# One-hot gate products of an expert layer in visits of four groups instead of two

## The diff under test

Four groups stand in each visit in place of two, at chunks 27, 71, 115 and so on: eight visits a layer. There are four buffers of one-hots; two of the `hot_row` buffers lie in the `gate` region, at KiB 52 and 54 of it. DVE makes the groups of a visit one after the other some nine chunks apart, the last at the distance that the first of a pair had; ACT's thresholds go by four.

```diff
-FIRST_PAIR = 7
-GROUP_AT = tuple(FIRST_PAIR + (n - n % 2) * HOT_SLABS * KB // GROUPS for n in range(GROUPS))
+FIRST_FOUR = 27
+EACH = HOT_SLABS * KB // GROUPS
+GROUP_AT = tuple(FIRST_FOUR + (n - n % 4) * EACH for n in range(GROUPS))
...
-HOTS = 2
+HOTS = 4
...
-        hot_rows_2 = [at(f"hot_row{i}", x_at + 2048 + i * 2048, [P, 2, PARTS, P, 2], FP16) for i in range(HOTS)]
+        hot_rows_2 = [at(f"hot_row{i}", x_at + 4096 + i * 2048, [P, 2, PARTS, P, 2], FP16) for i in range(HOTS // 2)]
...
+        hot_rows_2 += [tmp(f"hot_row{i}", 48 + 2 * i, [P, 2, PARTS, P, 2], FP16) for i in range(HOTS // 2, HOTS)]
...
-                    while n < GROUPS and GROUP_AT[n] + 1.4 + n % 2 * 1.3 < KB * (m + 1):
+                    while n < GROUPS and GROUP_AT[n] + 1.4 + n % 4 * 1.3 < KB * (m + 1):
                         gate_out(n)
                         n += 1
                     half_of(HOT_AT + m // RING * RING, 0, m % RING)
-                    while n < GROUPS and GROUP_AT[n] + 1.4 + n % 2 * 1.3 < KB * (m + 1) + 4.2:
+                    while n < GROUPS and GROUP_AT[n] + 1.4 + n % 4 * 1.3 < KB * (m + 1) + 4.2:
...
                 hot_rows(0)
                 next_lo()
-                hot_rows(1)
-                n = 2
+                n = 1
                 for m in range(HOT_SLABS):
-                    while n < GROUPS and GROUP_AT[n] + n % 2 * 3 < KB * m + 10:
+                    while n < GROUPS and GROUP_AT[n] - (3 - n % 4) * (EACH - 2) < KB * m + 10:
                         hot_rows(n)
                         n += 1
                     next_lo()
```

## What the kernel has to compute

```python
def block(xb):
    q = (xb @ w_pq).reshape(PEER_BLOCK, P_HEADS, 2, P_HALF)
    sc = jnp.einsum('thpc,hpkc->thpk', q, sub_keys)
    sv, si = lax.top_k(sc, TOPK)
    cand = (sv[..., 0, :, None] + sv[..., 1, None, :]).reshape(PEER_BLOCK, P_HEADS, TOPK * TOPK)
    cid = (si[..., 0, :, None] * N_KEYS + si[..., 1, None, :]).reshape(PEER_BLOCK, P_HEADS, TOPK * TOPK)
    fv, fi = lax.top_k(cand, TOPK)
    eid = jnp.take_along_axis(cid, fi, axis=-1)
    g = jax.nn.softmax(fv.astype(jnp.float32), axis=-1).astype(xb.dtype)
    ue = jnp.take(u_experts, eid, axis=0)
    ve = jnp.take(v_experts, eid, axis=0)
    a = jax.nn.gelu(jnp.einsum('thkd,td->thk', ue, xb), approximate=False)
    return jnp.einsum('thk,thkd->td', g * a, ve)
```

## Baseline

| what | before |
|---|---|
| time, median of 3 | 2049.43 us |
| profiled execution, its own time | 2049.61 us |
| its span | 2047.9 us |
| PE busy | 2021.5 us (99%) |
| DVE busy | 1585.5 us (77%) |
| ACT busy | 1230.3 us (60%) |
| `hot_row` x `hot_col` products (L1795) | 512, in 32 visits |
| PE's weight loads idle just before those ("issue") | 5.1 us over 32 visits |
| DVE `row_is`, `hot_col`, `hot_row`, from 525 to 756 us | mean 424, 423 and 2 x 420 ns a group |
| ACT copy of a group to `gate` (L822) | mean 593 ns |

### Profiler output for the unedited kernel

The page is one execution under the profiler, slowest core; times in us unless marked ns, Lnnn a source line. Parts: engine busy times, 40 slices in busy tenths (PEclk is TensorE's granted clock), DMA queues, the critical chain, the costliest instruction groups (busy, mean ns, idle before and its releaser), DMA issues.

```text
span 2047.9 us, 37662 instructions
## 1 busy us (share of the span) xinstructions
PE 2021.5 (99%) x11034; PEld 1731.2 (85%) x11034; DVE 1585.5 (77%) x3025; ACT 1230.3 (60%) x1901; POOL 823.8 (40%) x633
## 2 busy tenths in 40 slices
PE   8999999999999999999999999999999999999998
PEld 7888888888888888888888888888888887888886
DVE  7786769999887677676788858799988867777766
ACT  6545557788666555544565545577876655555443
POOL 3020114777874344332230201056777744333332
PEclk9999999999999999999999999999999999999999
DMA  6458467888878977877663775678888788888773
GB/s 230 151 195 297 166 197 210 220 233 209 239 202 255 311 262 261 282 263 241 209 195 126 238 293 164 197 212 214 236 224 227 212 259 301 260 262 287 257 243 124
DMA packets 215720, 469.19 MB, mean 229 GB/s; under 512 B 56880, under 2 KB 122416, under 8 KB 210512
## 3 DMA queue, kind: packets, MB, share of 16 engines
q1 hardware_dynamic: 173520, 430.06, 65.1%
q0 software_dynamic: 42112, 38.03, 9.2%
HBM read 414.38 MB, written 53.61 MB: 229 GB/s over the span
## 4 chain that ended last, share of the span: by engine, by line
PE 75%; DVE 14%; ACT 5%; issue 3%; DMA 2%; SPq 0%; ACTq 0%; DVEq 0%; POOL 0%; POOLq 0%
PE ps L1820 33%; PE ps L1434 22%; PE ps L1435 11%; DVE w_lo L909 5%; PE ps L1713 2%; ACT w_hi L781 2%; PE ps L1795 1%; DVE h_out L1174 1%; DMA raw<-slabs 1%; PE ps L1428 1%; DVE pick L1291 1%; ACT h_out L777 1%; PE ps L1842 1%; PE ps L1772 1%; PE ps L1695 1%
## 5 line engine op out<-in xcount | busy, mean ns | idle before, releaser
L909 DVE TENSOR_TENSOR w_lo<-raw,w_hi 128x1024 fp32r<-128x1024 f32 x674 | 839.2, 1245 | 294.3 <-ACT w_hi L854 190.0
L1434 PE MATMUL ps<-act,w_hi 128*128 128x512 f32 x2784 | 991.7, 400 | 8.0 <-ACT h_out L787 7.4
L1435 PE MATMUL ps<-act,w_lo 128*128 128x256 f32 x2784 | 779.7, 280 | 0.0
L1434 PEld LDWEIGHTS ps<-act,w_hi 128*128 128x128 f32 x2784 | 523.1, 188 | 133.1 <-ACT h_out L787 6.5
L1820 PE MATMUL ps<-w_hi,act 128*128 128x512 f32 x1936 | 596.9, 389 | 1.7 <-DVE act L1353 1.7
L544 POOL DMA_INDIRECT g_spread<-g_flat,place_u x256 | 470.9, 1840 | 279.6 <-DVE g_flat L1220 149.2
L1435 PEld LDWEIGHTS ps<-act,w_lo 128*128 128x128 f32 x2784 | 526.3, 189 | 0.3
L854 ACT ACTIVATE w_hi<-raw 128x1024 fp32r<-128x1024 f32 x248 | 263.2, 1061 | 317.6 <-PE ps L1820 317.5
L1820 PEld LDWEIGHTS ps<-w_hi,act 128*128 128x128 f32 x1936 | 363.5, 188 | 77.9 <-issue 2.1
L571 POOL TENSOR_TENSOR h_in<-h_in,gate 128x256 f32<-128x256 f32 x250 | 240.2, 962 | 432.0 <-DMA h_in<-h_park 431.8
L1820 PE MATMUL ps<-w_lo,act 128*128 128x512 f32 x968 | 376.6, 389 | 0.0
(11 more groups left out here) (276 smaller groups left out, 1843.9 us busy)
## 6 DMA issues: line engine op xcount, KB each, us to landing
raw<-slabs SPq DMA_DIRECT2D x680, 512.0 KB
h_park<-h_out SPq DMA_DIRECT2D x256, 128.0 KB
h_in<-h_park SPq DMA_DIRECT2D x250, 128.0 KB, 4.0
g_spread<-zeros POOLq DMA_DIRECT2D x16, 1024.0 KB, 6.1
gate<-g_spread POOLq DMA_DIRECT2D x16, 1024.0 KB, 7.0
g_spread<-g_flat,place_u POOLq DMA_INDIRECT x256
memT<-mem POOLq DMA_DIRECT2D x2, 1024.0 KB, 7.6
skT<-sub_keys POOLq DMA_DIRECT2D x2, 1024.0 KB, 6.1
```

What stands on the lines that cost most here:

```text
L909: nc.vector.tensor_tensor(w_lo[:, j].rearrange("p k c -> p (k c)"), raw[:, j, :], w_hi[:, j].rearrange("p k c -> p (k c)").bitcast(FP32), ...
L1434: nc.tensor.matmul(ps[:, j, :], w_hi[:, j, k, :], a[:, :, k, :], start=(k == 0), stop=False)
L1435: return nc.tensor.matmul(ps[:, j, hi * T:hi * T + T], w_lo[:, j, k, :], a[:, hi, k, :], start=False, stop=(k == KB - 1))
```

## Measured

New time over old: 1.0024, so close to no change.

The change makes the kernel slower: 2054.13 us median of 20 runs against 2049.03 us for before, ratio 1.0024 with a 95% interval of 1.0017 to 1.0032, which is 5 us. The spread is wider too. The 20 runs of before lie between 2047.00 and 2050.39 us, those of after between 2047.35 and 2061.89 us. The profiled run of after took 2050.35 us, so it shows a mild case.

What follows compares the result with a forecast made beforehand. PE was taken to bound the kernel where the change acts; 16 visits fewer at about 0.1 us of seam give 1.6 us, hence 2047.8 us, between 2045.0 and 2050.2 us.

Steps and rivals of the forecast that it cites:

- The time moves only by what PE itself does, or if another engine starts to be late.: 525 to 545 us: PE busy 20.00 of 20 us at full clock, DVE with 2.2 us to spare, ACT 5.3 us.
- the spreading of the groups: DVE makes a visit's groups nine chunks apart, not in a pair, some 1.6 us each; four buffers let them be made ahead.
- The seam: PE's loss around a visit beyond its sixteen products: about 0.1 us, 1.6 us gained by 16 visits fewer; at most 2.6 us.
- The pace of the chunks: PE's time per chunk, 0.36 or 0.34 us by place, cause unknown; a 0.004 us shift over 704 chunks gives 2.8 us either way.
- The way to slower: A visit needing four groups comes late on DVE; 0.4 us of waiting at each of 16 visits gives 2054 us.
- The copies to the gate, four in a row: Four copies cost ACT 2.4 us in a row against a PE visit of about 1.9 us; the ring of four slabs has room.

## Looking back

### Why the prediction was wrong

Forecast was 2047.8 us, between 2045.0 and 2050.2 us, 1.6 us faster by half as many seams between one-hot products and slabs on PE. Measured was 2054.13 us against 2049.03 us, 5 us slower, an outcome that the prediction gave a chance of 0.08.

**The main cause.** GpSimd's scatter of the gate ended 9 to 13 us later (656.4 and 1670.4 us against 643.0 and 1661.5 us), because with the one-hots made one group at a time more of its instructions started just behind the start of one of VectorE's `w_lo` subtractions: such an instruction takes 2.52 us in place of 1.55 us, and 20 and 19 of the last 54 in the two layers were held up like that, where 9 and 12 had been. GpSimd reads the gate back only after the scatter, waits for it, and only then makes the first operand of the value stage. In the kernel before, this read-back was issued 26.4 and 19.3 us before PE got to the value stage, with the change 14.1 and 13.1 us in one profile and 13.8 and 9.3 us in another. From 9.5 us down, four places in three kernels, PE lost 6.3 to 8.1 us; from 13 us up it lost at most 2.5 us. In a run of the changed kernel that took 2053.05 us PE stood still for 3.6 us there and lost 6.3 us in all; where it waited 4 us, in the kernel with only the one-hots made singly, it lost 2.8 us more at a granted clock of 0.57 and 0.75. With the one-hots made in pairs again and all else of the change in place the kernel took 2048.37 us (1.0002 of before); with the visits of two put back and the one-hots made singly it took 2052.34 us (1.0020). With the scatter shortened by an eighth the changed kernel took 2045.82 us. With the kernel before and nothing but a read-back held until 663.6 and 1683.8 us it took 2062.24 us.

**"The time moves only by what PE itself does, or if another engine starts to be late."** The rule was right, and the step that failed was the list of engines behind it. The prediction looked at VectorE and ScalarE, whose programs the diff changes, and saw in the spreading of the groups only a matter of buffers. It didn't look at GpSimd, whose program the diff leaves alone but which is held up by instructions of VectorE, and whose chain ends in the next stage; this cost stood at nothing in its sum and measured 5 us. Its row was on the page before: 470.9 us of scatter instructions, 1840 ns in the mean, where the shortest take 1548 ns.

**The seam: 0.1 us a visit, 1.6 us in all.** Right in kind, too large (its own rows give 0.97 - 0.88 = 0.09 us): 0.06 us a merged visit by the distances between the neighbouring products, 1.0 us in all.

**The pace of the chunks: up to 2.8 us either way.** The average went from 0.3502 to 0.3534 us in the first layer's stage, 1.1 us, and from 0.3471 to 0.3468 us in the second's. So about all of the seam's gain was lost to it: the stage with the visits took 277.1 us over the two layers in both kernels. With the one-hots made in pairs again the average was 0.3473 us in both layers. So it was with the scatter shortened, where PE, VectorE and ScalarE run the very programs of the change; making the one-hots singly therefore doesn't bring the slow pace by itself, and its cause stays open.

**The way to slower: a visit that waits for VectorE, 0.4 us each time, 2054 us.** It didn't come: in both profiles of the change PE waits for no one-hot. That its figure is the measured median is chance. (A group costs VectorE 1.69 us by the rows, 424 + 423 + 2 x 420 ns, and not some 1.6 us; nothing hangs on it.) The loss has another place, behind the stage, and another form: nothing in some runs (2047.35 us) and up to 13 us over before in others (2061.89 us). A range made of small sure terms couldn't hold that.

**The copies to the gate, four in a row.** They cost nothing that the runs show: with them in place and the one-hots in pairs the time is that of before.

**What stays open.** That the subtraction holds the scatter up is read from the rows, and what the late scatter costs from the runs. Why groups made singly bring more such meetings than groups made in pairs is argued from the periods (2.82 us held up, 2.8 us a slab), not shown: the changed kernel has up to five held-up instructions in a row, but the kernel with visits of two and the one-hots made singly never more than two, and still 21 of 54. A second, smaller loss of 1.8 to 2.5 us comes with a slab's load that is 3.3 to 5.0 us late; it is found in a profile of the change, in that with the one-hots in pairs and in that of before, and what makes the load late wasn't tested. How the 5 us of the median divide between the two over the runs without a profile can't be told.

### What to carry to other kernels

When a change shifts instructions of one engine in time, look at all that its neighbours do meanwhile, and follow the neighbour's chain to the next stage: an engine with slack on average can own the only path into what comes next. If the times of a changed kernel spread more than those of before, look for an edge that some runs cross; profiles of a mild and of a bad run and a deliberate delay at the suspected place show it. Count such times from the engine that has to be served, not from the start of the program. And a deadline with a low clock behind it is dearer than its wait: 4.05 us of waiting cost 6.9 us here.

### What the runs showed of the hardware

- An indirect DMA issue of GpSimd (128 offsets) takes 1.55 us alone and 2.48 to 2.59 us, in 45 of 50 cases, when a VectorE subtraction with two SBUF inputs (1.23 us) began up to 0.2 us before it (three took 3.8 to 4.0 us); one that starts 0.8 to 1.0 us into the subtraction takes 1.70 to 1.84 us. The Trainium skill, "DMA: Bandwidth & Descriptors", section "SWDGE vs HWDGE vs iDMA", says that GpSimd writes the descriptors of such DMAs into SBUF itself and that VectorE locks it out of this state in its two-port modes. No run here shows whether the hold is of that kind; what is held up is in any case the issue on GpSimd.
- Two engines with periods near each other can stay in step for a while: with 1.85 us stretched to 2.82 us, the period of the slabs, up to five scatter instructions in a row were held up in the changed kernel, at most three in the kernel before.
- Behind a wait of PE of 4.05 us the granted clock was at 0.50 of full speed (1.2 GHz) from 676 to 682 us, which cost 2.8 us.
- The pace of equal product pairs on PE has two values, about 0.347 and 0.354 us at full clock. In the changed kernel one held for the whole stage of the first layer and the other for that of the second; in the first layer of the kernel before they took turns.
